# Modulation projections on VectorE instead of TensorE, and separate semaphores for an expert's down weights

**Trace summary.** The page is one execution under the profiler, slowest core; times in us unless marked ns, Lnnn a source line. Parts: engine busy times, 40 slices in busy tenths (PEclk is TensorE's granted clock), DMA queues, the critical chain, the costliest instruction groups (busy, mean ns, idle before and its releaser), DMA issues. The chain is left out here.

```text
span 2352.4 us, 24630 instructions
## 1 busy us (share of the span) xinstructions
PE 2087.8 (89%) x9466; PEld 1077.9 (46%) x9466; DVE 543.4 (23%) x1352; ACT 488.6 (21%) x985; POOL 14.7 (1%) x22
## 2 busy tenths in 40 slices
PE   6999999988998799999998599998887988888884
PEld 3456444556443333333333358777765333333332
DVE  2200223255522311111111420223544111111102
ACT  3111234323100311111111311242202111111111
POOL 0000000000000000000000100000000000000000
PEclk8999999998999899999999799999988999999997
DMA  8343222110243299999996234441054799999993
GB/s 337 132 161 143 108 108 107 54 36 14 89 183 143 115 422 427 428 428 428 429 428 270 96 143 161 150 189 55 28 204 162 294 429 428 428 428 428 428 429 114
DMA packets 59493, 563.96 MB, mean 240 GB/s; under 512 B 7584, under 2 KB 7584, under 8 KB 20640
## 3 DMA queue, kind: packets, MB, share of 16 engines
q1 hardware_dynamic: 56976, 552.81, 57.5%
q0 software_dynamic: 2448, 10.22, 1.2%
HBM read 541.24 MB, written 21.76 MB: 239 GB/s over the span
## 5 line engine op out<-in xcount | busy, mean ns | idle before, releaser
L643 PE MATMUL psum<-hT,ring 128*128 128x512 f32 (+1 forms) x1664 | 593.3, 513 | 15.4 <-ACT hT L1150 9.0
L643 PEld LDWEIGHTS psum<-hT,ring 128*128 128x128 f32 x1664 | 316.7, 194 | 252.6 <-issue 223.8
L643 PE MATMUL psum<-slotA,mix 128*64 128x512 f32 x1536 | 345.4, 599 | 23.8 <-DMA slotA<-w_down_dram 22.3
L643 PE MATMUL psum<-slotB,mix 128*64 128x512 f32 x1536 | 346.1, 600 | 21.8 <-DMA slotB<-w_down_dram 20.6
L1150 ACT ACTIVATE mix<-psum 128x512 f32<-128x512 f32 (+2 forms) x290 | 149.4, 537 | 981.3 <-PE psum L643 943.5
L643 PEld LDWEIGHTS psum<-slotA,mix 128*64 128x64 f32 x1536 | 113.5, 138 | 229.1 <-issue 229.1
L643 PEld LDWEIGHTS psum<-slotB,mix 128*64 128x64 f32 x1536 | 113.9, 138 | 228.3 <-issue 228.3
L643 PE MATMUL psum<-hT,mix 128*64 128x512 f32 x768 | 179.7, 601 | 9.3 <-DVE mix L1839 9.3
L1843 DVE TENSOR_TENSOR mix<-mix,psum 64x512 f32<-64x512 f32 x64 | 44.2, 691 | 492.9 <-ACT mix L1150 492.9
L646 PE MATMUL psum<-consts,mix 64*128 64x64 f32 (+2 forms) x566 | 81.8, 271 | 64.8 <-DVE mix L1990 34.7
L643 PE MATMUL psum<-mix,ring 128*128 128x512 f32 (+1 forms) x384 | 128.6, 496 | 10.9 <-DVEq L1902 7.5
(11 more groups left out here) (187 smaller groups left out, 1113.2 us busy)
## 6 DMA issues: line engine op xcount, KB each, us to landing
slotA<-w_gate_dram SPq DMA_DIRECT2D x32, 2048.0 KB, 9.7
slotA<-w_up_dram SPq DMA_DIRECT2D x32, 2048.0 KB, 14.2
slotA<-w_down_dram SPq DMA_DIRECT2D x32, 2048.0 KB, 11.1
slotB<-w_gate_dram SPq DMA_DIRECT2D x32, 2048.0 KB, 9.7
slotB<-w_up_dram SPq DMA_DIRECT2D x32, 2048.0 KB, 14.2
slotB<-w_down_dram SPq DMA_DIRECT2D x32, 2048.0 KB, 11.3
ring<-win_dram SPq DMA_DIRECT2D x52, 1024.0 KB, 7.0
slotA<-wmod_dram SPq DMA_DIRECT2D x40, 1024.0 KB, 4.9
```

What stands on the lines that cost most here:

```text
L643: return nc.tensor.matmul(o, a, b, start=start, stop=stop)
```

**Starting point.**

| | us |
|---|---|
| median of 3 runs | 2353.72 |
| lowest, highest | 2353.70, 2355.11 |
| the profiled execution's own time | 2354.61 |
| its span in the trace | 2352.4 |
| TensorE busy | 2087.8 (89%) |
| VectorE busy | 543.4 (23%) |
| ScalarE busy | 488.6 (21%) |
| GpSimd busy | 14.7 (1%) |

**Computes.**

```python
for l in range(DEPTH):                      # 2 layers
    mod = (silu(c) @ w_mod[l] + b_mod[l])   # 6 parts of 1024: shift, scale, gate, shift2, scale2, gate2
    mod_c = (silu(c_ctx) @ w_mod[l] + b_mod[l])
    h = rmsnorm(x, g_norm1[l]) * (1 + mod[1]) + mod[0]        # hc likewise with mod_c
    p = h @ w_in[l]                         # 1024 x 6656: k, x, v, q, u, bv, z, gates
    y = merge(attention(rope(q), rope(k), v), gmlp(u, bv), mlstm(x, z), sigmoid(gates)) @ w_out[l]
    x = x + mod[2] * y
    h2 = rmsnorm(x, g_norm2[l]) * (1 + mod[4]) + mod[3]
    # 32 experts, two per token, every expert evaluated
    f = sum_of_two(wt * ((silu(h2 @ w_gate[e]) * (h2 @ w_up[e])) @ w_down[e]))
    x = x + mod[5] * f
return rmsnorm(x, g_final)
```

**Modification.** The 40 later modulation groups no longer run on TensorE. Their weights come in a transposed copy (`wmod_t`: 128 outputs on partitions, 1024 inputs along the free dimension), loaded two tiles (1 MB) at a time by GpSimd's queue into four buffers in `slotB`; both vectors are loaded onto every partition (`crow`), and VectorE computes each output tile and vector by one multiply-and-sum over 1024 columns: 96 such operations in layer 0 (they include the first 16 tiles of layer 1), 64 in layer 1. They stand ahead of the rotation of k, after the convolution, and after the rotation of q, by `MOD_SPLIT`. ScalarE waits for all of them ahead of the first gate chunk, since the gates are written to `slotB`. In the experts, gate and up loads count on one semaphore and the down load on another, and the down product alone waits for the latter.

```diff
+MOD_TILES = NMOD * KC
+MOD_LEFT = [[(0, i) for i in range(2 * MOD_FIRST, MOD_TILES)] + [(1, i) for i in range(2 * KC)],
+            [(1, i) for i in range(2 * KC, MOD_TILES)]]
+MOD_PAIRS = [len(m) // 2 for m in MOD_LEFT]
+MOD_BUFS = 4
+MOD_SPLIT = [(8, 20, MOD_PAIRS[0]), (10, MOD_PAIRS[1], MOD_PAIRS[1])]
...
+        crow = cut(slotA, 10240, 2, D)
+        mod_buf = [cut(slotB, 2 * D * i, 2, D) for i in range(MOD_BUFS)]
+        mod_junk = [slotB[:, 2 * D * MOD_BUFS + D * i:2 * D * MOD_BUFS + D * (i + 1)] for i in range(2)]
...
@@ sync: loads
-                    for c in range(2):
-                        if (g, c) in MOD_AT[l]:
-                            m = MOD_AT[l][g, c]
-                            sp.wait_ge(mod_mm, m)
-                            sp.dma_start(mring, wmod[m]).then_inc(mod_full, 16)
...
+                    sp.dma_start((slotA, slotB)[s][:, 4096 * i:4096 * (i + 1)], src).then_inc(down_full if i == 2 else gate_up_full, 16)
...
@@ tensor: dense_chunk
                 last.then_inc(dense_full, 1)
-                mod_turn_pending()
-                if (g, c) in MOD_AT[l]:
-                    m = MOD_AT[l][g, c]
-                    pe.wait_ge(mod_full, 16 * (m - MOD_FIRST + 1))
-                    pe.wait_ge(mod_out, m)
-                    mod_parts(cut(mring, 0, KC, COLS), pmod)
-                    unturned.append(m)
...
@@ tensor: experts
-                        pe.wait_ge(e_full[s], 48 * j + (48 + l * 24 * E))
+                        pe.wait_ge(gu_full[s], 32 * j + (32 + l * 16 * E))
                         wait_alone(pe, *since(mo_xc[l], e + 1))
                         moe_gate_up(s, w, mo_gu[l])
...
+                        pe.wait_ge(dn_full[s], 16 * j + (16 + l * 8 * E))
                         wait_alone(pe, *since(mo_ac[l], e + 1))
                         moe_down(s, w, mo_d[l])
...
@@ scalar
+                if g == NDENSE and c == 0:
+                    act.wait_ge(mod_used, 4 * sum(MOD_PAIRS[0:l + 1]))
                 dense_copy(l, g, c)
-                mod_store_pending()
-                if (g, c) in MOD_AT[l]:
-                    m = MOD_AT[l][g, c]
-                    act.wait_ge(mod_mm, m + 1)
-                    done(fn(mraw[m % 2], pmod[:, 0:COLS], ACT.Copy), mod_ev)
-                    unstored.append(m)
...
                 modulate(0, T, n1_nt[l], h_ready[l], modT[:, l, 0:KC, :], normA)
+                act.wait_ge(c_full, 16 * (l + 1))
+                done(fn(crow, crow, ACT.Silu), s_c)
...
@@ vector
+            def mod_pairs(l, a, b):
+                if a == 0:
+                    dve.wait_ge(s_c, l + 2)
+                for i in range(a, b):
+                    n = sum(MOD_PAIRS[0:l]) + i
+                    w = mod_buf[n % MOD_BUFS]
+                    dve.wait_ge(mod_full[n % MOD_BUFS], 16 * (n // MOD_BUFS + 1))
+                    for j in range(2):
+                        lm, m = MOD_LEFT[l][2 * i + j]
+                        for s in range(2):
+                            k = 4 * n + 2 * j + s
+                            if k >= 2:
+                                dve.wait_ge(mod_used, k - 1)
+                            V.tensor_tensor_reduce(mod_junk[s], w[:, j, :], crow[:, s, :], 1.0, 0.0, ALU.mult, ALU.add,
+                                                   modT[:, lm, m, s:s + 1]).then_inc(mod_used, 1)
...
+                mod_pairs(l, 0, MOD_SPLIT[l][0])
                 for i in range(WC):
                     rope(l, i)
                 conv(l)
+                mod_pairs(l, MOD_SPLIT[l][0], MOD_SPLIT[l][1])
                 for i in range(WC, 2 * WC):
                     rope(l, i)
+                mod_pairs(l, MOD_SPLIT[l][1], MOD_SPLIT[l][2])
                 gmlp(l)
...
@@ gpsimd
+            def mod_loads(l):
+                pool.dma_start(crow.rearrange("p s k -> p (s k)"), crow_in).then_inc(c_full, 16)
+                for i in range(MOD_PAIRS[l]):
+                    n = sum(MOD_PAIRS[0:l]) + i
+                    if n >= MOD_BUFS:
+                        pool.wait_ge(mod_used, 4 * (n - MOD_BUFS + 1))
+                    lm, m = MOD_LEFT[l][2 * i]
+                    src = wmod_t[MOD_TILES * lm + m:MOD_TILES * lm + m + 2].rearrange("t p k -> p t k")
+                    pool.dma_start(mod_buf[n % MOD_BUFS], src).then_inc(mod_full[n % MOD_BUFS], 16)
```

More of the change, by code:

```diff
@@ L122, with build @@
 MOD_FIRST = 8
-MOD_BEHIND = [sorted([(g, 1) for g in range(NDENSE + 8)] + [(4, 0), (6, 0)]), [(g, 1) for g in [0, 1, 2, 3, 4, 5, 7, 10] + list(range(NDENSE, NDENSE + 8))]]
-MOD_AT = [{place: MOD_FIRST + l * MODG + i for i, place in enumerate(MOD_BEHIND[l])} for l in range(2)]
-def build(nc, xt_in, consts_in, small_in, early_in, wmod, win, wbr, wout, w_gate, w_up, w_down, out, y_dram):
+MOD_TILES = NMOD * KC
[4 more added lines that the diff above has]
+MOD_SPLIT = [(8, 20, MOD_PAIRS[0]), (10, MOD_PAIRS[1], MOD_PAIRS[1])]
+def build(nc, xt_in, consts_in, small_in, early_in, crow_in, wmod, wmod_t, win, wbr, wout, w_gate, w_up, w_down, out, y_dram):
     stack = ExitStack()
@@ L185, in build @@
         oN = cut(slotA, 8832, H, P)
-        mring = slotA[:, 10240:10240 + RW]
+        crow = cut(slotA, 10240, 2, D)
+        mod_buf = [cut(slotB, 2 * D * i, 2, D) for i in range(MOD_BUFS)]
+        mod_junk = [slotB[:, 2 * D * MOD_BUFS + D * i:2 * D * MOD_BUFS + D * (i + 1)] for i in range(2)]
         DV1 = DV + 1
@@ L278, in build @@
         bank = [psum[:, 512 * i:512 * i + 512] for i in range(8)]
-        pmod = bank[3]
         def heads(b, part):
@@ L357, in build @@
         dense_out = sem("dense_chunk_copied")
-        f_sq = [Entry(sem("fin_squares"), 0)]
         f_mm = sem("fin_summed")
@@ L365, in build @@
         first_full = [sem(f"first_mods_full{i}") for i in range(MOD_FIRST // 2)]
-        mod_full = sem("mod_group_full")
+        mod_full = [sem(f"mod_pair_full{i}") for i in range(MOD_BUFS)]
+        mod_used = sem("mod_pair_used")
+        c_full = sem("c_rows_loaded")
         ring_full = [sem(f"ring_full{i}") for i in range(2)]
-        e_full = [sem(f"expert_full{i}") for i in range(2)]
+        gu_full = [sem(f"gate_up_full{i}") for i in range(2)]
+        dn_full = [sem(f"down_full{i}") for i in range(2)]
         rms_in, rms_out = sem("mean_squares"), sem("inverse_roots")
-        s_small, s_early = apart("small_loaded"), apart("early_loaded")
+        s_small, s_early = counted("small_loaded", 16), counted("early_loaded", 16)
         n1_sq = counted("n1_squares", KC)
+        f_sq = [Entry(n1_sq[0].sem, KC + NTILE)]
         n1_ac = counted("n1_accumulated", KC - 1)
@@ L544, in row, with expert @@
                 return src[bass.ds(i, 1), :, :].rearrange("a p n -> (a p) n")
-            def expert(l, s, e, full, parts=(0, 1, 2)):
+            def expert(l, s, e, gate_up_full, down_full, parts=(0, 1, 2)):
                 for i in parts:
                     src = (w_gate, w_up, w_down)[i][bass.ds(l * E + e, 1), :, :].rearrange("a p f -> (a p) f")
-                    sp.dma_start((slotA, slotB)[s][:, 4096 * i:4096 * (i + 1)], src).then_inc(full, 16)
+                    sp.dma_start((slotA, slotB)[s][:, 4096 * i:4096 * (i + 1)], src).then_inc(down_full if i == 2 else gate_up_full, 16)
             early = slotA[:, 9344:9344 + EARLY_W]
@@ L583, in _ @@
                         sp.wait_ge(*since(ml_y[l], 2 - l))
-                    expert(l, 0, 0, e_full[0], (i - 1,))
+                    expert(l, 0, 0, gu_full[0], dn_full[0], (i - 1,))
                 for s in range(2):
@@ L589, in _ @@
                 for i in range(3):
-                    expert(l, 1, 1, e_full[1], (i,))
+                    expert(l, 1, 1, gu_full[1], dn_full[1], (i,))
                     if i + 2 < OUTG:
@@ L605, in _ @@
                         wait_alone(sp, *since(mo_gu[l], 2 * j + (s - 1)))
-                        expert(l, s, 2 * j + s, e_full[s], (0, 1))
+                        expert(l, s, 2 * j + s, gu_full[s], dn_full[s], (0, 1))
                         wait_alone(sp, *since(mo_d[l], 2 * j + (s - 1)))
-                        expert(l, s, 2 * j + s, e_full[s], (2,))
+                        expert(l, s, 2 * j + s, gu_full[s], dn_full[s], (2,))
                         wait_alone(sp, *since(mo_y[l], 2 * j + (s - 1)))
@@ L618, in _ @@
                         wait_alone(sp, *since(xt_mm[l], 5 * b))
-                        expert(l, 0, e, xt_w[l].sem)
+                        expert(l, 0, e, xt_w[l].sem, xt_w[l].sem)
                 with sp.Else():
@@ L656, in mod_turn @@
             def mod_turn(m):
-                pmod = pmods[m % 4 if m < MOD_FIRST else 0]
+                pmod = pmods[m % 4]
                 for c in range(2):
@@ L865, in ml_unit @@
                     pe.wait_ge(*since(ml_st[l], n))
-                else:
-                    pe.wait_ge(mod_out, MOD_FIRST + sum(len(MOD_AT[i]) for i in range(l + 1)))
                 if with_h(l, seg):
@@ L1198, in mod_store_pending @@
                     k = 2 * (m % MODG)
```

(26 more changed lines are left out.)

**Forecast.** The prediction took TensorE to set the pace in the input projections and transfers in layer 1's experts. It summed 68 - 4 - 7 + 5 = 62 us, so 2354 - 62 = 2292 us, range 2272 to 2318 us.

**After the run.** The kernel now needs 2.7% less time.

| | before | after |
|---|---|---|
| median | 2354.09 us (4 runs) | 2291.73 us (4 runs) |
| lowest, highest | 2353.70, 2355.11 | 2287.85, 2297.01 |
| ratio, 95% interval | | 0.9733 (0.9719 to 0.9746) |
| the profiled execution's own time, its span | 2354.61, 2352.4 | 2293.92, 2292.2 |
| TensorE busy | 2087.8 | 2027.3 |

What follows compares the result with a forecast made beforehand.

Steps and rivals of the forecast that it cites:

- 1.4 to 2.2 us a group, 1.7 on average, for 40 groups: 68 us: Input projections: each modulation group's products and transpose hold TensorE's chunks back; moving 40 groups takes 68 us off TensorE.
- Four microseconds off for groups that stand in attention: Layer 0's attention: some 8 groups stand where TensorE has gaps already, so 4 us are taken off the gain.
- Ten pairs ahead of layer 1's key rotation give back 7 us: Layer 1's projections: 40 VectorE operations, 52 us, end near 1398, TensorE arrives near 1391; about 7 us lost.
- the estimate of 1.29 us: VectorE: price of each multiply-and-sum over 1024 columns, from the nearest row's 1.28 us; 124 us in layer 0, 83 in layer 1.
- eight pairs were expected to just about fit: Layer 0, ahead of the key rotation: eight pairs take VectorE 41 us and about fit.
- Layer 1's last expert gains 5 us, the steady state nothing: Layer 1's experts: transfers keep the pace; only the last expert's gate and up products start during the 4.9 us down load.
- the sum: Whole kernel: 68 - 4 - 7 + 5 = 62 us gained, from 2354 to 2292 us.

**Why the time fell by 62 us.**

The main cause: TensorE set the pace of the input projections, and 40 modulation groups with their transposes, 24 of them in the projections and 16 in attention, left its program for VectorE, which was idle there. With all of the change but the semaphores' split the kernel took 2295.4 us against 2353.8 us before, 58 us less; the split alone, without the move, took 5.2 us off. The moved work is free where it went, as far as the runs can tell: with the late modulation left out altogether the kernel took 2291.7 us (2285.4 to 2293.4), as long as with it (2291.7 us, 2287.9 to 2297.0).

Point by point, as the prediction had it, with lengths of stretches from one trace of each kernel:

- **1.4 to 2.2 us a group, 1.7 on average, for 40 groups: 68 us. Right in the projections.** Layer 0's projections, with 16 groups, became 27.2 us shorter and layer 1's, with 8, 13.3 us: 40.5 us for 24 groups, 1.7 us each. This holds the new wait of 1.9 us in layer 0, which the prediction did not see: ScalarE waited 6.4 us for the load of the two vectors ahead of copying the first chunks, and TensorE for ScalarE. Without that load the same eight chunks took 57.9 instead of 59.3 us.
- **Four microseconds off for groups that stand in attention. Too little; this step failed.** The prediction named only the 8 groups in layer 0's attention, 8 x 1.7 - 4 = 9.6 us. Layer 1 has 8 in its attention too, and they went in at the full 8 x 1.7 = 13.6 us, together 23.2 us. Attention gained 7.9 us in layer 0 and 9.3 us in layer 1, 17.2 us. The rows of the kernels, by engine, for the stretch from the gated MLP to mLSTM show what became of the rest (the kernel before, layer 0 and layer 1; the changed kernel, the same; last, layer 0 of the changed kernel with the semaphores' split undone, whose program is the same there; the columns are length, TensorE busy, weight loads, VectorE, ScalarE, GpSimd, the granted clock, the transfers' share and GB/s):

```profile
271.80:457.66 185.86, 172.11 (x700) 88.63 (x697) 55.47 (x138) 64.72 (x165) 0.00 (x0) 0.97 0.26 97
...
1495.87:1603.59 107.72, 100.71 (x589) 76.77 (x588) 32.73 (x76) 39.18 (x100) 0.00 (x0) 0.97 0.41 157
```

```profile
244.23:422.23 178.00, 161.45 (x538) 82.72 (x537) 55.51 (x138) 60.49 (x149) 0.00 (x0) 0.96 0.16 54
...
1449.82:1548.27 98.45, 89.93 (x434) 71.74 (x432) 32.74 (x76) 34.90 (x85) 0.00 (x0) 0.95 0.28 97
```

```profile
243.71:418.90 175.19, 158.62 (x537) 80.66 (x536) 55.47 (x138) 60.54 (x149) 0.00 (x0) 0.98 0.16 54
```

  TensorE lost 10.7 us of work in layer 0 and 10.8 us in layer 1, but its idle time rose from 13.8 to 16.6 us and from 7.0 to 8.5 us: it waits for the chain of the attention steps, where its groups had filled the time. An example is the first attention step after a gate chunk in layer 0, without a gap before, and with a wait for ScalarE after:

```profile
287.43 1.53 PE L643 MATMUL psum<-slotA 64*128 64x256 f32 x8
```

```profile
261.06 0.70 PE L646 MATMUL psum<-slotA 64*128 64x256 f32 x4
262.10 0.71 PE L646 MATMUL psum<-slotA 128*128 128x128 f32 x4 [0.33 <-ACT slotA L1143]
```

  The work that VectorE took over is not the reason, since with the late modulation left out the idle time is 16.2 and 8.5 us. The granted clock went from 0.97 to 0.96 and from 0.97 to 0.95, and that has a price too. The last row has 0.98 and the same idle time of 16.6 us, and is 2.8 us shorter. Layer 1's attention, in the kernel with four more pairs ahead of the rotation, had 0.96 and the same 8.5 us of idle time and took 97.1 us, 1.3 us less. So layer 0's gain is 8 to 11 us by the run, layer 1's 9 to 11 us; why the clock falls in one run and not in another was not tried.
- **Ten pairs ahead of layer 1's key rotation give back 7 us. It did not happen.** The place was right, the price of one operation was not: the estimate of 1.29 us was the length of a single operation of the same width, while in a row they start every 1.15 us. Forty take 45.9 us instead of 52 us; they start 11.1 us after the first chunk, and from the first chunk to the rotation TensorE takes 57.6 us. VectorE was through 1.2 us before it was needed. How near that is to the edge showed when four more pairs were put ahead of the rotation: TensorE waited 18.0 us there and the kernel took 2309.4 us, 17.7 us more. In layer 0, where eight pairs were expected to just about fit, VectorE was through 5.8 us before TensorE's first rotation product.
- **Layer 1's last expert gains 5 us, the steady state nothing. Right.** The last gate and up products began 494.7 us after the routing with the split and 499.8 us without it, in kernels alike but for that. By the medians the split is worth 5.2 us on the kernel before and 3.7 us on the changed one, and the latter is within the scatter of four runs. The pace did not change: with the split alone an expert follows the last one every 15.30 us, as before. TensorE still waits 1.5 us for weights ahead of an expert, now for the up weights, and the transfers move 428 GB/s as before. In the trace this stretch gained 6.1 us; the last down products, 5.35 us before, take 3.65 us, and do so too where the split alone was undone. Layer 0's experts and what stands around them did not change: 568.9 and 569.3 us from the routing to layer 1's first chunk, since TensorE has no such wait there.
- **Not in the sum:** mLSTM, branches and output of both layers, with layer 0's experts, took 3.9 us longer together, though the change only takes one transpose a layer out of TensorE's program there. Of this, 2.9 us stand in layer 0's branches and output, where the granted clock was 0.97 before and 0.95 after. The kernel with the split alone, which has the same work there as the one before, took 161.4 us for that stretch, against 159.4 us before and 162.3 us after, so 2.0 us of it come without the move, and one trace of each kernel cannot say more. In layer 1's first mLSTM segment it is not scatter: 45.9 us with the modulation on TensorE, in both such kernels, and 47.6 to 47.7 us in all four without. The granted clock there is 0.93 before and 0.89 after; in the 10 us before it falls TensorE is idle 1.7 us, where it was idle 1.4 us before. What made the clock fall for longer was not tried.

The total came within 1 us of the forecast, 62.4 us by the medians, but that is in part luck, as errors cancelled: by the traces 7 us expected to be lost at the rotation were not, while 6 us less came out of attention and 4 us went in the stretches that were left out of the sum.

The Trainium skill, in "VectorE: DVE Perf Modes", section "The TRN2 errata", gives a VectorE operation from SBUF to SBUF 58 cycles and, where no faster mode applies, one more per element, at 0.96 GHz. By that an estimate for 1024 columns is 1.13 us. The trace agrees with it in the distance between starts, 1.15 us, and not in the length of a row, 1.22 us.

The Trainium skill's "Vector Engine (DVE) Microarchitecture Reference", section 7, "Points that are easy to get wrong", says of one accumulating instruction form that two sources in SBUF that are not bf16 halve its throughput. If that held here, an estimate is over 2 us an operation, and forty of them would have held the rotation back by some 40 us. The rows of this kernel show no such halving: the multiply-and-sum over two float32 operands in SBUF, which this trace names a custom operation, starts every 1.15 us.

**What to carry to other kernels.**

Small products threaded between the large ones of the engine that sets the pace cost more than their own time, here 1.7 us a group against 1.4 us for its products and its transpose. Moving them to an idle engine gave all of it back only where the first engine set the pace without gaps; in attention, where it also waits for a chain of steps, 0.6 to 0.8 of it. Price the moved work by the distance between starts in a row of such operations, and place it by when its next consumer needs the engine: here 1.2 us of room decided between no cost and the full cost of each further operation. Separate semaphores for what is needed first and last of a transfer-bound load shortened the end by about the last load's time (2.1 MB, 5 us), not the period (15.30 us an expert).

**What the runs showed of the hardware.**

- Multiply-and-sum over 128 x 1024 float32: 1.22 us by its row, 1.15 us from start to start, with a row of 0.08 us for reading the accumulator that overlaps the next operation.
- GpSimd's issue of a 1 MB load of two tiles has rows of 0.70 us, 40 of them; beside VectorE busy nine tenths of the time, none of VectorE's operations waited for its weights. TensorE's chunks did not get slower beside the transfers: 6.88 us each at 321 GB/s (57.78 to 99.06) and 6.87 us at 259 GB/s (130.45 to 185.38), both at a granted clock of 1.00.
- The four runs of the changed kernel lie 9 us apart and follow the mean granted clock: 2287.85 us at 0.957, 2289.54 at 0.955, 2293.92 at 0.953 and 2297.01 at 0.950. The first four of the kernel before lay 1.4 us apart, 13 later ones 7.3 us. Differences of under 4 us between two kernels need many runs here.
